# Places of their own for the first eight weight chunks of two expert mixtures

## What was changed

Eight of the 1 MB places are added in memory that is free in these stretches: rows of the shared work area, and the context tokens' half of the residual. The first eight chunks of the second and of the third mixture are marked; they no longer go through the ring, which skips them, so that the six chunks that it holds when a mixture begins are chunks 8 to 13. SyncE starts the first four of the eight at the head of the out-projection's phase, before it feeds the ring, three at the head of the router logits' phase, and the last one in that phase after the zeros have been written to memory. The transposed token rows `H2` of these two mixtures move from rows 0 to 3 of the work area to rows 40 to 43. The diff, cut (`spares=0` and `spares=1` are given to the two calls of `gated_residual`, and `use_spares` is called ahead of each mixture's chunks):

```diff
+SPARES = 8
...
+        self.spare_landed = [ctx.enter_context(nc.semaphore(f"spare_landed_{i}")) for i in range(SPARES)]
+        self.spare = {}
...
+    def in_ring(self, n):
+
+        return n - sum(m < n for m in self.spare)
+
     def slot(self, n, a, b):
-        at = (n % RING) * SLOT
+        if n in self.spare:
+            return self.spare_rows[self.spare[n][0]][:, 0:a * b].rearrange("p (a b) -> p a b", a=a)
+        at = (self.in_ring(n) % RING) * SLOT
         return self.ring[:, at:at + a * b].rearrange("p (a b) -> p a b", a=a)
 
+    def use_spares(self, first):
+
+        for i in range(SPARES):
+            self.spare[first + i] = (i, self.spare_uses)
+        self.spare_uses += 1
+
+    def load_spares(self, sp, places, use):
+        for i in places:
+            n = next(m for m, at in self.spare.items() if at == (i, use))
+            src = self.chunks[n]
+            sp.dma_start(self.slot(n, src.shape[1], src.shape[2]), src).then_inc(self.spare_landed[i], 16)
+
     def feed(self, sp, consumed):
 
-        upto = min(self.fed_base + consumed + RING, len(self.chunks))
-        for n in range(self.issued, upto):
-            if n >= RING:
-
-                sp.wait_ge(self.released.sem, n - RING + 1)
-            src = self.chunks[n]
-            sp.dma_start(self.slot(n, src.shape[1], src.shape[2]), src).then_inc(self.landed[n % RING], 16)
-        self.issued = max(self.issued, upto)
-        self.fed_base += consumed
+        consumed_to = self.fed_base + consumed
+        ring = [n for n in range(len(self.chunks)) if n not in self.spare]
+        while self.issued < len(ring):
+            r = self.issued
+            if r >= RING:
+                if ring[r - RING] >= consumed_to:
+                    break
+
+                sp.wait_ge(self.released.sem, ring[r - RING] + 1)
+            src = self.chunks[ring[r]]
+            sp.dma_start(self.slot(ring[r], src.shape[1], src.shape[2]), src).then_inc(self.landed[r % RING], 16)
+            self.issued += 1
+        self.fed_base = consumed_to
 
     def take(self, pe):
 
         n = self.taken
         self.taken += 1
-        pe.wait_ge(self.landed[n % RING], 16 * (n // RING + 1))
+        if n in self.spare:
+            i, use = self.spare[n]
+            pe.wait_ge(self.spare_landed[i], 16 * (use + 1))
+        else:
+            r = self.in_ring(n)
+            pe.wait_ge(self.landed[r % RING], 16 * (r // RING + 1))
         return self.slot(n, self.chunks[n].shape[1], self.chunks[n].shape[2])
...
-    project(K, "output projection", 4, len(tiles), product, drain)
+    beside = ()
+    if spares is not None:
+        beside = ({"at": 0, "sync": lambda sp: K.load_spares(sp, (0, 1, 2, 3), spares)},)
+    project(K, "output projection", 4, len(tiles), product, drain, beside=beside)
...
-    H2 = rows(0, 8).rearrange("p (t a) n -> p t (a n)", a=2)
+    H2 = (rows(0, 8) if NT == 4 else rows(40, 4)).rearrange("p (t a) n -> p t (a n)", a=2)
...
     with K.phase("router logits") as block:
+        @block.sync
+        def _(sp):
+            if NT == 2:
+                K.load_spares(sp, (4, 5, 6), label - 1)
+                sp.wait_ge(K.zeros_written, K.arrived["zeros_written"] + 16)
+                K.load_spares(sp, (7,), label - 1)
+
...
+        K.spare_rows = [K.X[:, 0:2, :].rearrange("p a n -> p (a n)")]
+        K.spare_rows += [take(a, 4).rearrange("p a n -> p (a n)") for a in (0, 12, 52, 44, 48, 4, 28)]
```

More of the change, by code:

```diff
@@ L113, in take @@
         self.taken += 1
-        pe.wait_ge(self.landed[n % RING], 16 * (n // RING + 1))
+        if n in self.spare:
[4 more added lines that the diff above has]
+            pe.wait_ge(self.landed[r % RING], 16 * (r // RING + 1))
         return self.slot(n, self.chunks[n].shape[1], self.chunks[n].shape[2])
+    spare_uses = 0
     fed_base = 0
@@ L660, in spread_beside, with gated_residual @@
     return {"tensor": tensor, "scalar": scalar}
-def gated_residual(K, tiles, YT, section, spread_before=False):
+def gated_residual(K, tiles, YT, section, spread_before=False, spares=None):
     streams = (0, 1) if len(tiles) == 4 else (0,)
@@ L2933, in build @@
         K.chunks += [columns(A["odd_w_out"][0], c) for c in range(4)]
+        K.use_spares(len(K.chunks))
         K.chunks += [pair_chunk(*(G(n, 1) for n in first_moe), *at) for at in pair_order(16, D)]
@@ L2966, in stages @@
             yield "swa"
-            gated_residual(K, LAT, YT, 2)
+            gated_residual(K, LAT, YT, 2, spares=0)
             modulated(K, 1, LAT, HT)
@@ L2983, in stages @@
             yield "second"
-            gated_residual(K, LAT, YT, 2)
+            gated_residual(K, LAT, YT, 2, spares=1)
             modulated(K, 1, LAT, HT)
```

## What the kernel has to compute

```python
def odd_layer_tail(x, y, g1, sc2, sh2, g2):          # second layer
    x = x + g1 * y                                   # y = attention @ w_out
    h2 = rms_norm(x, norm_ffn_g) * (1.0 + sc2) + sh2
    f = routed_moe(h2, router_w, router_b, moe_w_gate[1], moe_w_up[1], moe_w_down[1])
    return x + g2 * f

def expert_block(xblk, e):                           # all three mixtures
    hid = silu(xblk @ w_gate[e]) * (xblk @ w_up[e])
    return hid @ w_down[e]                           # weighted and summed by token
```

## Where the time went without the edit

| | |
|---|---|
| median of three runs | 2494.61 us |
| the profiled execution, its span | 2501.82 us, 2500.0 us |
| busy: TensorE, VectorE, ScalarE, GpSimd | 2015.4, 658.9, 434.7, 81.8 us |
| mean DMA rate over the span | 266 GB/s |
| the weights' queue | 625.49 MB, 64.4% of 16 engines' span |
| products of the mixtures with the down matrices, and with gate and up of the second (L2291) | 413.4 us busy, 128.1 us idle before them, 40.3 us of it ended by a transfer from `moe_w_down` |
| products with gate and up of the third mixture (L2304) | 119.8 us busy, 24.4 us idle before, 14.6 us of it ended by a transfer from `w_gate` |
| median from issue to landing of a chunk of the second mixture | 8.6 to 10.0 us |

### One profiled run, no edit

The page is one execution under the profiler, slowest core; times in us unless marked ns, Lnnn a source line. Parts: engine busy times, 40 slices in busy tenths (PEclk is TensorE's granted clock), DMA queues, the critical chain, the costliest instruction groups (busy, mean ns, idle before and its releaser), DMA issues. The chain is left out here.

```text
span 2500.0 us, 31443 instructions
## 1 busy us (share of the span) xinstructions
PE 2015.4 (81%) x12959; PEld 1108.3 (44%) x12959; DVE 658.9 (26%) x1787; ACT 434.7 (17%) x813; POOL 81.8 (3%) x87
## 2 busy tenths in 40 slices
PE   6978977778799999999499967777777576768874
PEld 4843654557433333333185652222222254645552
DVE  1271037852201010101335530000000246341112
ACT  2141014531110001000214320000000044111110
POOL 0000000000000000000100000000000000011111
PEclk9988989989699999999798979999999887879998
DMA  7401269952499999999720029999999812149996
GB/s 283 104 18 51 68 235 363 353 177 93 155 385 364 407 380 398 393 388 397 276 85 18 19 101 422 421 421 420 420 419 421 332 55 89 68 182 407 409 409 242
DMA packets 178345, 665.41 MB, mean 266 GB/s; under 512 B 19948, under 2 KB 63761, under 8 KB 141332
## 3 DMA queue, kind: packets, MB, share of 16 engines
q1 hardware_dynamic: 163128, 625.49, 64.4%
q0 software_dynamic: 10944, 23.09, 2.5%
q10 hardware_dynamic: 4124, 14.72, 1.5%
HBM read 653.78 MB, written 26.23 MB: 272 GB/s over the span
## 5 line engine op out<-in xcount | busy, mean ns | idle before, releaser
L2291 PE MATMUL PS<-ring,AREA 128*64 128x512 f32 x1792 | 413.4, 603 | 128.1 <-DMA ring<-moe_w_down_in 40.3
L2031 PE MATMUL PS<-ring,AREA 128*32 128x512 f32 x4608 | 508.5, 596 | 0.8 <-DMA ring<-moe_w_up_in 0.8
L132 PE MATMUL PS<-ring,AREA 128*128 128x256 f32 (+2 forms) x1496 | 331.1, 384 | 8.8 <-PEq L88 8.0
L132 PEld LDWEIGHTS PS<-ring,AREA 128*128 128x128 f32 x1496 | 285.7, 192 | 53.0 <-issue 12.9
L2291 PEld LDWEIGHTS PS<-ring,AREA 128*64 128x64 f32 x1792 | 142.4, 138 | 362.5 <-issue 344.0
L2031 PEld LDWEIGHTS PS<-ring,AREA 128*32 128x32 f32 x4608 | 144.5, 110 | 327.3 <-issue 320.3
L132 PE MATMUL PS<-AREA 128*64 128x128 f32 (+5 forms) x616 | 130.8, 377 | 25.1 <-PEq L88 22.1
L2304 PE MATMUL PS<-ring,AREA 128*64 128x256 f32 x1024 | 119.8, 387 | 24.4 <-DMA ring<-w_gate_in 14.6
L132 PE MATMUL PS<-AREA,ring 128*128 128x512 f32 (+1 forms) x336 | 116.1, 507 | 1.8 <-PEq L88 1.1
L557 PE MATMUL PS<-IDENT,AREA 128*128 128x128 f32 x248 | 44.5, 359 | 87.4 <-PEq L88 87.4
L2304 PEld LDWEIGHTS PS<-ring,AREA 128*64 128x64 f32 x1024 | 84.0, 139 | 51.1 <-issue 18.5
(11 more groups left out here) (362 smaller groups left out, 1651.7 us busy)
## 6 DMA issues: line engine op xcount, KB each, us to landing
ring<-moe_w_gate_in SPq DMA_DIRECT2D x128, 1024.0 KB, 8.6
ring<-moe_w_up_in SPq DMA_DIRECT2D x128, 1024.0 KB, 10.0
ring<-moe_w_down_in SPq DMA_DIRECT2D x128, 1024.0 KB, 8.6
ring<-ada_w_in SPq DMA_DIRECT2D x48, 1024.0 KB, 10.2
ring<-w_gate_in SPq DMA_DIRECT2D x32, 1024.0 KB, 9.9
ring<-w_up_in SPq DMA_DIRECT2D x32, 1024.0 KB, 10.4
ring<-w_down_in SPq DMA_DIRECT2D x32, 1024.0 KB, 10.3
ring<-w_ada_in SPq DMA_DIRECT2D x24, 1024.0 KB, 8.7
```

The source lines that it names most:

```text
L132: ins = pe.matmul(out, left, right, start=first and i == 0, stop=last and i == len(pairs) - 1, skip_group_check=True)
L2031: ins = pe.matmul(K.PS[32 * j:32 * j + 32, bank, :], left[:, k, b * P + 32 * j:b * P + 32 * j + 32], w[i // 2][:, i % 2, half * 512:half * ...
L2291: ins = pe.matmul(K.PS[i * C:i * C + C, first_bank + half, :], left[:, (2 * c + k) * P + i * C:(2 * c + k) * P + i * C + C], pair[i][:, k, ...
```

## Timing with the edit

New time over old: 0.9977, so close to no change.

The changed kernel takes 2491.91 us, the median of 20 runs (2483.9 to 2499.71), against 2498.12 us for the kernel before, also in 20 runs (2490.98 to 2502.18). The ratio is 0.9977 with a 95% interval of 0.9966 to 0.9988: faster by 3 to 8 us. In the traces the spans are 2500.0 and 2483.5 us, but of these 16.5 us the first 10 lie ahead of the change: the products of the out-projection, beside which the first extra loads run, start at 1421.77 us before and at 1411.72 us after, and all work ahead of them is the same. So each stretch is measured from its own start.

The account below looks back on a forecast made before the run. Weights' transfers were taken to bound both mixtures; 5.4 and 2.0 us won, with about 1 us for dearer chunks offset by SyncE's wait, gave 7.4 us of 2494.6: likeliest 2487 us, between 2481 and 2495 in 8 cases of 10.

Parts of the forecast that it names:

- the weights' transfers bind both mixtures: Middle of second and third mixture: DMA engines busy 1.01 of the time, at 420 and 407 GB/s; TensorE has slack.
- only the difference between eight transfers and four pairs of products is won: Starts of both mixtures: 20.0 us less 14.6 us wins 5.4 us; 20.6 us less 18.6 us wins 2.0 us.
- no ring place is released before the fifth pair: Mixture starts: eight chunks are read from their own places first, so the queue stands still until the fifth pair.
- SyncE's new wait for the zeros in the logits' phase: Logits' phase: a cost set at a like amount to the dearer chunks' gain, perhaps 1 us in all.
- The 1 us set against it: Mixtures' shared queue: rows of tokens make a chunk a little dearer than its bytes, perhaps 1 us more in all.
- the 0.3% that had the same chance as more than 0.3%: Whole kernel: within 0.3% had chance 0.46, faster by over 0.3% also 0.46, slower by over 0.3% 0.08.
- The time of 2487 us: Whole kernel: likeliest time after the change, 7.4 us won of 2494.6 us.
- The strongest way to slower: Routing's path: spare loads hold up zeros and tokens' rows some 8 us per mixture, giving about 2503 us.

## Looking back

### Why the prediction was right, and where a term was off

The main cause of the measured outcome: the change takes eight transfers (20.0 and 20.6 us of queue time) out of each mixture, but the queue then stands still while TensorE reads the eight extra places, which are used only once, so that just the difference is won, 5.0 us in the second and 2.05 us in the third mixture. The shares show it directly (1% of the DMA engines' time from 10 to 20 us into the second mixture, 101% before), and a further run shows it is the cause: with the same eight places filled again and again through the mixture, and the same loads ahead of it, the queue does not stand still, the two mixtures are 19.4 and 17.3 us shorter than before the change, and the kernel takes 2457.2 us, 0.984 of the kernel before (0.9815 to 0.9864).

- That the weights' transfers bind both mixtures: right. The rates in their middles are 420 and 403 GB/s at full share after the change too. The Trainium skill's page "DMA: Bandwidth & Descriptors" (section Bandwidth) has 425 GB/s for a load of 16 MB by a core streaming alone; the trace agrees, with 420 GB/s over 300 us of 1 MB loads, several of them in flight at a time.
- That only the difference between eight transfers and four pairs of products is won: right, and the sizes were close: 5.4 us forecast against 5.0 us for the second mixture, 2.0 against 2.05 us for the third. The first ring transfer was expected 14.6 us later in the second mixture; the DMA engines' idle time there grew by 14.7 us.
- The reason given for it, that no ring place is released before the fifth pair, told half of it. With the ring's chunks read first and the extra places after them, the first release came 6.6 us into the second mixture in place of 20.4, and the queue stood still later instead; that won only 2.8 us more in each mixture. What counts is how many of the places are filled again, not which are read first. The Trainium skill's page "Perfetto Trace Analysis" (section Optimization Strategy) reads a gap that repeats on the engine that should be saturated as a possible lack of memory for the next tile. The gap here was single, with some 15 us more idle time of the DMA engines in the second mixture. In its cause the trace agrees, as filling the same eight places again closed it, at the same rate of some 420 GB/s.
- SyncE's new wait for the zeros in the logits' phase was set at about 1 us in all and measured at 1.7 us: TensorE waited 1.40 and 1.16 us for the barrier of all engines, and 0.41 us in both as soon as the wait for the zeros was taken away with the loads left in. This is one of the two mis-sized terms. The wait can hide: in the run whose extra places were filled a second time SyncE waited 4.4 us for the zeros ahead of the second mixture, but the logits' products took 6.98 us in place of 5.0, and TensorE waited 0.41 us.
- The 1 us set against it, because the rows of tokens, gathered by GpSimd through the same DMA engines, make a chunk dearer and so its removal worth more, did not show: the forecast from the plain bytes was 5.4 and 2.0 us, and 5.0 and 2.05 us came. This is the other term. The sum by the trace is 5.0 + 2.05 - 1.7 = 5.3 us, where 7.4 us was forecast; the measured ratio says 5.7 us (3.0 to 8.5). So it was faster, by 0.23%, within the 0.3% that had the same chance as more than 0.3%.
- The time of 2487 us was 4.9 us low. 1.2 us of that is the gain (medians 6.2 us apart, where 7.4 was forecast), and 3.5 us is the base: the kernel before had 2494.61 us in three runs and has 2498.12 us in twenty. The runs of one kernel spread over 11 to 16 us, more than the whole gain.
- The strongest way to slower, that the extra loads hold up zeros and rows on the path of routing by some 8 us in each mixture: not seen. The traces show, from the turn of the normed tokens to the mixture's first product 31.3 us after and 32.1 us before at the second, 39.2 and 38.7 us at the third. At the second, 2.0 us of clock are in favour of the changed kernel (4.99 against 6.98 us for the logits' products, at a granted clock of 0.72 against 0.50), so without them it lost some 1.2 us there. The wait of TensorE for the mixture's first rows stayed the same: 4.87 us after and 4.89 us before, 4.65 and 4.87 us at the third.

### What to carry to other kernels

In a stretch that is bound by transfers, loading ahead wins the time of the transfers only if the queue can run on while the loaded data are used: before adding places, ask when each comes back, and follow the queue's first issue inside the stretch. Here a buffer that was filled once and read once shifted the queue's idle time into the stretch, and what was left was its transfer time less some 15 us in the second and 18 us in the third mixture in which it was read. Where the same memory can serve as a deeper ring, that is worth more: here 40 us in place of 6.

### What the runs showed of the hardware

That the third mixture would change its bound was not forecast. With the eight places filled again to the mixture's end, TensorE waited for the gathered token rows in place of the weights, 14.0 us in ten waits from 2260 us on, where the changed kernel has 3.1 us in three from 2270 us on. The rows do not land later there: its ten gathers in that stretch land 8.2 us after their issue (median; 7.7 to 8.7), those of the changed kernel 8.0 us (7.7 to 10.0). TensorE, which no longer waits for weights, comes to them sooner. Beside idle DMA engines a gather is much quicker: the first two of the third mixture in the changed kernel, issued at 2196.9 and 2204.3 us, land in 3.1 and 3.3 us, at a DMA share of 0.05 and 0.07 in that time. So a gather lands some 5 us later beside the stream of weights; by how much the mixture would shorten without that was not tested.
